# Hybrid decoder layer on eight cores: a new table of slots and filler transposes, the meta block's high and low parts in one pass, decay matrices from two wide matmuls of split factors

**Profile.** One profiled execution on the slowest core, in us unless ns is written; L12 is line 12 of the kernel. 1 busy time (PEld: TensorE's weight loads), 2 busy tenths in 40 slices (PEclk: granted clock), 3 DMA queues, 4 the chain that ended last, 5 costly groups with the idle time before them and its releaser, 6 DMA issues.

```text
span 413.5 us, 6771 instructions; the slowest of 8 cores (412.5 to 413.5 us)
## 1 busy us (share of the span) xinstructions
PE 394.3 (95%) x2668; PEld 375.8 (91%) x2668; DVE 284.3 (69%) x510; ACT 199.9 (48%) x359; POOL 15.6 (4%) x32
## 2 busy tenths in 40 slices
PE   5999999989999998999999999999999999999993
PEld 2899999989989998999999999999999999998772
DVE  3777350587866747779678774788459796679784
ACT  3666421573616453452565433664146554354672
POOL 3311000000000000000000000100001000000010
PEclk9999999999999999999999999999999999999998
DMA  7942570461623507056015110131105135128941
GB/s 213 322 141 59 130 172 2 119 193 49 182 71 101 154 3 202 2 154 152 0 52 153 52 51 2 53 101 52 51 2 151 54 95 161 51 61 254 294 156 51
DMA packets 12594, 44.62 MB, mean 108 GB/s; under 512 B 1666, under 2 KB 1667, under 8 KB 12564
## 3 DMA queue, kind: packets, MB, share of 16 engines
q1 hardware_dynamic: 12564, 44.21, 36.7%
HBM read 43.68 MB, written 0.52 MB: 107 GB/s over the span
## 4 chain that ended last, share of the span: by engine, by line
PE 74%; DVE 14%; issue 6%; ACT 4%; DMA 2%; POOL 1%; POOLq 0%; ACTq 0%; DVEq 0%
PE ps L1299 13%; PE ps L1301 13%; PE ps L1300 13%; PE ps L1249 6%; DVE n_lo L924 5%; PE ps L1359 3%; PE ps L1361 3%; PE ps L1360 3%; PE ps L1442 3%; ACT n_hi L716 2%; PE ps L1350 2%; PE ps L1345 2%; PE ps L1353 2%; DVE ps L1058 2%; PE ps L1394 1%
## 5 line engine op out<-in xcount | busy, mean ns | idle before, releaser
L1299 PE MATMUL ps<-u_hl,t_hi 128*128 128x346 f32 (+1 forms) x384 | 126.0, 328 | 2.5 <-DVE k_flat L1030 1.4
L1301 PE MATMUL ps<-u_hl,t_lo 128*128 128x346 f32 (+1 forms) x384 | 123.4, 321 | 0.0
L1300 PE MATMUL ps<-u_hl,t_hi 128*128 128x346 f32 (+1 forms) x384 | 123.3, 321 | 0.0
L1299 PEld LDWEIGHTS ps<-u_hl,t_hi 128*128 128x128 f32 x384 | 72.2, 188 | 3.8 <-DVE k_flat L1030 1.7
L1128 DVE SCALAR_TENSOR_TENSOR region<-region,par 128x346 f32<-128x346 f32 (+1 forms) x108 | 62.4, 578 | 15.9 <-ACT region L846 13.3
L1300 PEld LDWEIGHTS ps<-u_hl,t_hi 128*128 128x128 f32 x384 | 72.2, 188 | 0.1
L1301 PEld LDWEIGHTS ps<-u_hl,t_lo 128*128 128x128 f32 x384 | 72.2, 188 | 0.0
L924 DVE TENSOR_TENSOR n_lo<-raw_w,n_hi 128x1024 fp32r<-128x1024 f32 (+1 forms) x47 | 57.6, 1251 | 12.7 <-ACT n_hi L716 12.7
L796 ACT COPY region<-ps 128x346 f32<-128x346 f32 (+1 forms) x36 | 16.2, 450 | 84.1 <-PE ps L1301 84.1
L716 ACT CAST n_hi<-raw_w 128x1024 fp32r<-128x1024 f32 (+1 forms) x48 | 48.6, 1052 | 4.2 <-PE ps L1485 2.2
L1359 PE MATMUL ps<-n_hi,u_hl 128*128 128x256 f32 (+2 forms) x168 | 48.2, 287 | 1.1 <-DVE n_lo L924 1.1
(11 more groups left out here) (218 smaller groups left out, 587.2 us busy)
## 6 DMA issues: line engine op xcount, KB each, us to landing
raw_w<-w_chunks SPq DMA_DIRECT2D x54, 512.0 KB, 4.6
region<-seq SPq DMA_DIRECT2D x8, 512.0 KB, 10.1
raw_w<-in_w_out SPq DMA_DIRECT2D x8, 512.0 KB, 5.1
region<-in_w_out SPq DMA_DIRECT2D x8, 512.0 KB, 6.3
raw_w<-w_wide SPq DMA_DIRECT2D x2, 544.0 KB, 13.6
gates<-seq SPq DMA_DIRECT2D x1, 512.0 KB, 8.1
convs<-in_final_norm_w SPq DMA_DIRECT2D x1, 512.0 KB, 9.0
out<-convs SPq DMA_DIRECT2D x2, 256.0 KB, 2.5
```

The costliest lines, as they stand in the source:

```text
L1299: eng.matmul(dst[:, 0:cb - ca], hi, u_hi[:, k, ca:cb], start=k == 0, stop=False)
L1300: eng.matmul(dst[:, 0:cb - ca], hi, u_lo[:, k, ca:cb], start=False, stop=False)
L1301: ins = eng.matmul(dst[:, 0:cb - ca], lo, u_hi[:, k, ca:cb], start=False, stop=k == KD - 1)
```

**Starting point.**

| | us |
|---|---|
| time, median of 3 | 415.24 (414.95 to 415.3) |
| the profiled execution's own time | 415.19 |
| its span, slowest core | 413.5 (cores 412.5 to 413.5) |
| TensorE matmul busy | 394.3 (95%) |
| VectorE busy | 284.3 (69%) |
| ScalarE busy | 199.9 (48%) |
| GpSimd busy | 15.6 (4%) |
| one subtraction for a low part on VectorE (`n_lo`, 128x1024), mean | 1.251 |

**Computes.**

```python
# D_MODEL 1024, SEQ 1024, N_META 16, CHUNK 128; 4 attention heads; SSM: 16 heads of 64, 4 groups, state 128
h = concat([meta, x])                                  # 16 meta tokens in front of 1024
u = rmsnorm(h, norm_w)
proj = einsum('bld,de->ble', u, w_in)                  # 7184 columns
q, k, v, g_attn, c_b, c_c, c_h, g_conv, z, xbc, dt = split(proj)
y_attn = rmsnorm(softmax(q1 k1') v - lam * softmax(q2 k2') v) * silu(g_attn)
y_conv = c_b * causal_dwconv(c_c * c_h, sconv_w) * silu(g_conv)
xs, bm, cm = split(silu(causal_dwconv(xbc, conv_w) + conv_b))
dt = softplus(dt + dt_bias); adt = -exp(a_log) * dt
acum = cumsum(adt)                                     # in a chunk of 128 tokens
lmat = exp(where(causal, acum[l] - acum[s], -inf))     # the decay matrices, one for each head
y_ssm = gated_group_rmsnorm(chunked scan of xs, bm, cm with lmat + xs * d_skip, z)
out = rmsnorm(h + concat([y_attn, y_conv, y_ssm]) @ w_out)[:, 16:]
```

**Patch.** The table of slots: some jobs move by a few slots, and for 22 slots the number of splits ahead of and behind the slot's jobs is set one by one (before: two, behind the jobs but for two kinds of unit). The beginning: TensorE does 10 filler transposes behind the first matmuls and 8 behind the first block's transposes, into a bank that is written over later; the low part of the first chunk moves from GpSimd to VectorE, where it stands in the list ahead of the low part of the first block of tokens. The meta block: its high part in columns 0 to 15 and its low part in columns 32 to 47 form one left side of 48 columns, so that two rounds of eight matmuls stand in place of three; ScalarE copies rows 32 to 47 out and VectorE adds rows 0 to 15. The decay matrices: the left side is the constant strict triangle, the right side the other triangle times the high and the low part of `adt`, 512 columns each.

```diff
-CONV_AT, C_TAPS_AT = 6, 3
+JOBS_AT = {"lam": 2, "lam_out": 4, "dt": 1, "dt_end0": 2, "dt_end1": 4, "dt_end2": 9, "dt_sums": 14, "q_turn": 3, "conv": 3, "c_taps": 3, "c_gate": 9, "conv_turn": 1}
+HEAD_AT = {0: (1, 3, 4, 6, 7, 8, 10), 1: (1, 4, 4, 6, 7, 8, 10), 2: (1, 2, 4, 6, 9, 8, 10), 3: (1, 4, 4, 6, 7, 8, 10)}
+SPLITS_IN = {16: (1, 1), 18: (0, 1), 23: (1, 0), 24: (0, 2), 25: (1, 1), 27: (0, 0), 30: (0, 1), 31: (0, 1), 33: (0, 0), 34: (1, 0), 36: (0, 1), 37: (0, 0), 39: (0, 1), 40: (0, 1), 41: (0, 3), 42: (0, 2), 43: (2, 0), 44: (0, 2), 46: (0, 1), 48: (2, 0), 49: (0, 1), 50: (0, 0)}
 SPLITS = 2
+BUSY = (10, 8)
...
-        if splits_first:
-            self.splits()
+        ahead, behind = SPLITS_IN.get(self.slot, (SPLITS, 0) if splits_first else (0, SPLITS))
+        self.splits(ahead)
...
-        if not splits_first:
-            self.splits()
+        self.splits(behind)
...
-    for slots, job in ((2, ("dt", 0)), (3, ("dt_end", 0)), (4, ("dt_end", 1)), (9, ("dt_end", 2)), (12, ("dt_sums", 0))):
...
-            jobs = [(1, ("scores", (n, 0))), (3, ("scores", (n, 1))), (4, ("mix", n)), (6, ("turn_a", n)), (7, ("values", n))]
+            at = HEAD_AT[n]
+            jobs = [(at[0], ("scores", (n, 0))), (at[1], ("scores", (n, 1))), (at[2], ("mix", n)), (at[3], ("turn_a", n)), (at[4], ("values", n))]
...
+        seg_hl = (y_hi[:, 4:8, :], y_lo[:, 4:8, :])
...
+        u_meta = q_flat[:, 0:KD * META_M].rearrange("p (k n) -> p k n", k=KD)
...
@@ gpsimd
-                if step == "split" and a == 0:
-
-                    raw, hi, lo = chunk_views(a)
-                    eng.wait_ge(unit_hi, 1)
-                    eng.tensor_tensor(lo, raw, hi.bitcast(F32), ALU.subtract).then_inc(unit_lo, 1)
@@ scalar
+                    if X_ORDER[a] == 0:
+                        eng.copy(u_meta[:, :, 0:META], src)
...
+                        else:
+                            eng.copy(v_tok[0:r, b, n * UW:(n + 1) * UW], src[32:32 + r, 0:UW]).then_inc(v_meta, 1)
+                            if n == 1:
+                                eng.copy(dt_x[0:r, b, :], src[32:32 + r, UW:UWX]).then_inc(v_meta, 1)
...
                 elif step == "seg":
                     wait_filled(eng, "seg", a, "m")
+                    if a > 0:
+                        wait_filled(eng, "scan", a - 1, "m")
+                    else:
+                        eng.wait_ge(c_ok, 1)
@@ vector
+                    if X_ORDER[a] == 0:
+                        eng.memset(u_meta[:, :, META:32].bitcast(F32), 0.0)
+                        eng.tensor_tensor(u_meta[:, :, 32:32 + META], src, u_meta[:, :, 0:META].bitcast(F32), ALU.subtract)
...
+                        v = v_tok[0:r, 0, n * UW:(n + 1) * UW]
+                        eng.wait_ge(v_meta, n + 1)
+                        ins = eng.tensor_tensor(v, src[0:r, 0:UW], v, ALU.add)
...
                 elif step == "seg_in":
...
-                    eng.tensor_tensor(lmat[:, :, :], strict[:, :].unsqueeze(1).to_broadcast([P, R, P]),
-                                      adt[:, OWN, R * a:R * (a + 1)].unsqueeze(2).to_broadcast([P, R, P]), ALU.mult).then_inc(seg_in, 1)
+                        own(eng, eng.tensor_copy(adt_hl[:, 0, :].bitcast(F32R), adt[:, OWN, :]))
+                        own(eng, eng.tensor_tensor(adt_hl[:, 1, :].bitcast(F32R), adt[:, OWN, :], adt_hl[:, 0, :], ALU.subtract))
+                    for s, to in enumerate(seg_hl):
+                        eng.tensor_tensor(to, tri[:, :].unsqueeze(1).to_broadcast([P, R, P]),
+                                          adt_hl[:, s, R * a:R * (a + 1)].unsqueeze(2).to_broadcast([P, R, P]), ALU.mult).then_inc(seg_in, 1)
@@ tensor
+            def keep_busy(times):
+
+                for _ in range(times):
+                    turn(pb[1][:, 0:P], tri[:, :])
+
+            keep_busy(BUSY[0])
...
+                    if a == 0:
+                        keep_busy(BUSY[1])
...
+                        if kind == "V" and b == 0:
+
+                            if step == "project" and n == 0:
+                                continue
+                            eng.wait_ge(freed["s"], at // 2 + 1)
+                            for k in range(KD):
+                                if k % HK == 0:
+                                    eng.wait_ge(unit_lo, 2 * u + k // HK + 1 if u > 0 else 2)
+                                eng.matmul(dst[0:META_M, 0:w], u_meta[:, k, :], hi[:, k, :], start=k == 0, stop=False)
+                                ins = eng.matmul(dst[0:META_M, 0:w], u_meta[:, k, :], lo[:, k, :], start=False, stop=k == KD - 1)
+                            ins.then_inc(done, 1)
+                            continue
...
                 elif step == "seg":
-                    eng.wait_ge(seg_in, a + 1)
-                    for r in range(R):
-                        ins = eng.matmul(m_ps[:, r * P:(r + 1) * P], lmat[:, r, :], tri[:, :], start=True, stop=True)
+                    for s, of in enumerate(seg_hl):
+                        eng.wait_ge(seg_in, 2 * a + s + 1)
+                        ins = eng.matmul(m_ps.rearrange("p (r n) -> p r n", r=R), strict_r[:, :], of, start=s == 0, stop=s == 1)
                     ins.then_inc(filled["m"], 1)
```

**Effect.** Run time went down by 2.4%.

The changed kernel takes 405.81 us (405.72 to 405.91, 4 runs) against 415.27 us; the ratio is 0.9763 with a 95% interval of 0.9744 to 0.9782. That is 9.5 us off, where 6.3 were forecast and the range ended at 406.3.

What follows compares the result with a forecast made beforehand. TensorE, busy 394.3 of 413.5 us, was taken to bound the kernel where the change acts. Decay matrices 1.5, meta block 1.8, beginning 1.0 and table 2 sum to 6.3 us off 415.24: 409.0 us, range 406.3 to 412.5.

Steps and rivals of the forecast that it cites:

- the one on the table of slots: In the new table of splits and jobs: 2 us of TensorE's waits for VectorE behind K evacuations counted as gone.
- two rows of the list of waits: Behind K evacuations: TensorE waits 1.5 and 1.4 us for VectorE, of which 2 us were counted as gone.
- VectorE has room over the whole kernel: Over the 413.5 us span: VectorE, busy 284.3 us, was said to have room.
- The meta block (the 16 meta tokens): In each of two V units: three rounds of 0.91 us drop to two, saving about 1.8 us.
- The decay matrices: 1.5 us forecast: In four groups: 0.81 us of TensorE each becomes about 0.45 us, saving about 1.5 us.
- The extra pass of 0.68 us on VectorE for each group: In the groups: this pass of 512 columns, with the meta block's adds some 3 us on VectorE, is hidden.
- The beginning: 1.0 us forecast: First transposes and matmuls: fillers bring full pace earlier, some 2 us, half eaten by the moved subtraction; gain 1.0 us.
- The strongest other side: Pace stays low, moved subtraction delays first block 1.25 us, moved jobs add some 4 us: 416.5 us; chance of slower 0.04.

**Why the prediction was wrong in size.**

The forecast was faster, 409.0 us; the kernel took 405.81 us against 415.27. The direction was right, and so was the account of the meta block and of the decay matrices. The step that failed is the one on the table of slots, that is, on when VectorE and ScalarE do the small jobs and the splits (a cast for the high part of a chunk of weights, a subtraction for its low part) between the pieces of projection. Of TensorE's waits for VectorE's evacuations of K tiles, 1.5 and 1.4 us, the prediction counted 2 us as gone. The table is worth 6.1 us.

- **The main cause: the table of slots, 6.1 us.** The new slots of jobs and splits alone, put into the kernel before, brought its ratio to 0.9853, which is 6.1 us; the old table in the changed kernel lost 6.1 us again (ratio 0.9911 against 0.9763). In the trace TensorE gains 5.89 us between the first matmul of the first q unit and that of the first B tile, a stage without any of the other changes. The prediction took two rows of the list of waits as what there was to win. All waits of this stage add up to 5.6 us in that list, and to 7.2 us by the starts of successive matmuls, of which 1.8 us are left. A matmul's record lasts 0.32 us while the next starts after 0.16, so each of the ten waits shows about 0.16 us too short, or not at all.
- A page of the Trainium skill bears on this: Perfetto Trace Analysis, in its section Identifying the Most-Contended Engine, holds that the busy share of matmuls is not a good measure of how close TensorE is to its limit, since its instructions are pipelined. The trace agrees: by the busy time, 111.29 us of the 117 from 73 to 190 us, 5.7 us are idle, where the starts show 7.2.
- **What made those waits.** VectorE takes its work in the order of the list. Before, the convolution job (3.2 us) and two low parts of weights (2.35 us) stood ahead of the evacuation of the first third of the last K tile. The last third of that tile needs the same bank of the accumulator memory, which came free at 161.85 us, so TensorE started 1.73 us after its last matmul and not 0.16. VectorE wasn't short of time in sum: it was busy 84.14 of the 117 us from 73 to 190. The order was the trouble. The prediction did say that VectorE has room over the whole kernel, but left 0.9 of those 2.9 us to stay and every other wait of the stage at nothing, without a reason.
- **The old order also made the cores differ.** From the first q unit to the last matmul the eight cores of the kernel before took 331.57 to 333.03 us, those of the changed kernel 325.35 to 325.39. The time is that of the slowest core.
- **Jobs and splits were fitted to each other.** With the old splits alone 3.0 us were lost, with the old slots of jobs alone 5.0 us, together more than the 6.1 us of the table.
- **The meta block (the 16 meta tokens): 1.8 us forecast, 1.94 measured.** Two rounds of eight matmuls in place of three took 0.91 us off the first V unit and 1.03 off the second, whose matmuls have 272 columns and not 256. Right, as far as the traces show; no run had it alone.
- **The decay matrices: 1.5 us forecast, 1.74 measured at the four groups, 1.3 kept.** The prediction's own numbers, 0.81 less 0.45 us four times, add up to 1.4 and not 1.5. Two matmuls of 512 columns took 0.47 us in place of 0.81, and every group gained 0.43 in all. Behind the last group 0.44 us came back: ahead of the last unit before the output, TensorE waited for VectorE's low parts, 1.10 us from start to start in place of 0.66. That distance is 1.10 to 1.14 us in the traces of all six kernels with the new decay matrices and 0.66 to 0.68 in the two with the old, whichever table they have. Why VectorE didn't come to those low parts earlier stays open. The extra pass of 0.68 us on VectorE for each group was hidden, as forecast.
- **The beginning: 1.0 us forecast, about 0.1 measured.** This term missed as well. It was a gain of 2 us by the filler transposes, half of it eaten by the first chunk's subtraction, moved from GpSimd to VectorE; nearly all of it is eaten. The fillers did what was said: the second block's transposes took 1.19 us and not 1.97, and four matmuls 0.63 and not 1.05. But TensorE then waited 1.29 us for the first block's low part, behind the moved subtraction. From the first matmul of all to the second block's first the median of the cores was 14.78 us before and 14.93 after, the mean 14.87 and 14.80. Without the fillers, the subtraction on VectorE all the same, these times were 15.03 to 16.99 us on four cores, and the slowest of these took 406.1 us (median of nine executions) where it took 404.1 at most with them. With the fillers, and the subtraction on GpSimd, they were 14.28 to 14.71, for VectorE's other subtraction then took 2.58 us and TensorE waited 1.37 us for that. So the fillers make good what the move would cost, and little more. Another 0.22 us of the profiled difference are a row of norm weights that landed earlier, no work of the change.
- **The strongest other side**, that the moved jobs would add some 4 us of waits, has no trace: in the stage where they moved the waits fell from 7.2 to 1.8 us. Its own terms also add up otherwise: 415.24 less 1.5 and 1.8, plus 1.25 and 4, is 417.2 and not 416.5.

The parts that the traces show, 5.9 + 1.9 + 1.3 + 0.15 + 0.2, give the 9.5 us. Had the table's term been taken at 5.9 and the beginning's at 0.1, the forecast would have been 1.5 + 1.8 + 0.1 + 5.9 = 9.3 us, or 405.9.

**What to carry to other kernels.**

When one engine is near its limit and waits for an engine that is not, look at the order in which the other takes its work: what stands ahead of the evacuation that frees a bank decides, not the sum of its work; here moving jobs by one to three slots, and splits by a slot or two, gave 6.1 us, where all the rest of the change gave 3.7. Count TensorE's idle time from the starts of successive matmuls, not from the records' ends or the list of waits. Work taken off one engine beside another's is only worth it where the two don't hold each other up; read the duration of both while they overlap. Filler work is judged together with what stands beside it, and on the slowest core: here it brought about 2 us over the same kernel without it, yet almost nothing over the kernel before.

**What the runs showed of the hardware.**

A subtraction of 128x1024 fp32 with both inputs in SBUF takes VectorE 1.22 us alone. In the kernel before, GpSimd did one of the same size at the same time:

```profile
12.81 2.38 POOL L685 TENSOR_TENSOR n_lo<-raw_w,n_hi 128x1024 fp32r<-128x1024 f32 x1 [2.80 <-ACT n_hi L716]
...
13.72 2.56 DVE L924 TENSOR_TENSOR n_lo<-raw_w,n_hi 128x1024 fp32r<-128x1024 f32 x1 [0.67 <-ACT n_hi L716]
```

GpSimd ended at 15.19 and VectorE at 16.28, 1.09 us later: nearly its whole time alone. Seven cores of the kernel before show 2.55 or 2.56 us, and the eighth, where VectorE began later, 1.80, which ended 1.08 us behind GpSimd as well. Put on VectorE one after the other, as in the kernel after, with the first block's low part between them, the second ends at 15.98. The Trainium skill, SBUF — State Buffer, section "SBUF: two separate sides", has it that a VectorE instruction with two SBUF inputs and a GpSimd one that reads SBUF take a shared pair of ports as an exclusive lock, so that the later one waits the earlier out; both ends above agree, but for the 0.13 us between 1.09 and the 1.22 of a subtraction alone.

At the beginning TensorE ran at half pace, eight transposes in 1.97 us and not 1.04, while the granted clock of that stretch read 1.00, the same as later (busy time by stretch of the kernel before; the column before the last two is the granted clock):

```profile
8.80:13.40 4.60, 3.95 (x18) 3.55 (x19) 3.09 (x4) 2.62 (x3) 1.14 (x2) 1.00 0.97 297
...
20.00:60.00 40.00, 40.00 (x340) 39.36 (x339) 25.21 (x42) 20.85 (x36) 2.92 (x6) 1.00 0.52 134
```

With idle time of 2.4 and 0.6 us between its work TensorE stayed at half pace until about 17 us; with fillers in those gaps it left it by 12 us. Without them two of four cores left it at 15 us, and one only behind 19 us: the moment differs between cores of one run.
